# Norms over heads and the memory's norm moved inside the q/k/v products, the opening reordered, sine tables moved to GpSimd

## The diff under test

A new function, `qkv_normed`, replaces `qkv_products` and the `grouped_norm` stage behind it in three places (both cross attentions, the differential attention); in the cross attention it also takes in the memory's norm. Squares of a unit (two tiles of features) are taken on ScalarE when the unit has been copied out; the sum of a unit is multiplied one unit later on TensorE; q's roots are taken at the fifth tile, k's at the ninth; the inverses are split in two halves and spread by products in the fp32r format from the seventh tile on. In the cross attention VectorE adds the two halves of a unit's squares first, so that a unit takes one pick product instead of two. The opening loads x and the first gain first, and turns only that gain before the first products; other rows follow at its end. The tables of the second block's mixer are built by GpSimd. The differential attention's alibi table, on GpSimd as before, is now built beside the products. In the sparse attention, the weight splits run three tiles ahead.

```diff
-        stage(core, pe=pe, act=act, dve=dve, uses=len(order))
+        stage(core, pe=pe, act=act, dve=dve, pool=beside.tables_pool if beside else None, uses=len(order))
...
-            core.hi(e, core.taken + WS_BUFS)
+            core.hi(e, core.taken + (1 if opening else WS_BUFS))
...
-            core.lo(e, core.taken + WS_BUFS)
+            core.lo(e, core.taken + (1 if opening else WS_BUFS))
...
     norm_stage(core, core.x, core.XS, at_col("norm_xattn_2", 8 * layer), 0, extra_sp=sp)
 
-    def sp(e):
-        e.wait_ge(*mem_landed.at(0))
-    stage(core, sp=sp)
     qk = a(0, 16 * T).rearrange("p (n t) -> p n t", t=T)
     vN = a(4096, TT * D).rearrange("p (t d) -> p t d", t=TT)
     oT = a(6144, 8 * T).rearrange("p (n t) -> p n t", t=T)
     SCR = 8192
-    with core.scoped("memory_split", [P, 2, KD, T], F32R) as MS:
-        norm_stage(core, mem, MS, at_col("norm_mem_2", 8 * layer), 0)
-        qkv_products(core, core.XS, MS, qk, vN, None)
 
     def gain(j):
         which, r = at_col("xa_q_gain_2" if j < 8 else "xa_k_gain_2", 2 * layer)
         return core.cols[:, which, r + j % 2:r + j % 2 + 1]
 
-    gpe, gact, gdve = grouped_norm(core, qk, 16, MD, "norm_xattn", gain, SCR)
-    stage(core, pe=gpe, act=gact, dve=gdve)
+    def mem_gain(k):
+        which, r = at_col("norm_mem_2", 8 * layer + k)
+        return core.cols[:, which, r:r + 1]
+
+    with core.scoped("memory_split", [P, 2, KD, T], F32R) as MS:
+        qkv_normed(core, 1, gain, qk, vN, (mem, MS, mem_gain, mem_landed))
...
+def qkv_normed(core, per_unit, gain, qk, vN, memory=None, lead=None, pool=None):
...
+    SUMS, SPREAD = 6, (7, 7, 7, 2, 7, 2, 3, 6)
+    v_bank = lambda half, tt: 4 * (1 - half) + tt
+    mem, MS, mem_gain, mem_landed = memory or (None, core.XS, None, None)
+
+    def pe(e):
+        def pick(u):
+            cols = slice(u // 4 * T, u // 4 * T + T)
+            if u == 0 and memory:
+                e.wait_ge(*mem_split.at(4))
+            if u == 4:
+                e.wait_ge(*roots.at(1))
+            if one:
+                e.wait_ge(*halves_added.at(u + 1))
+                first = u % 4 + 1
+                last = nc.tensor.matmul(ps[0:R, SUMS, cols], c("pick_all")[:, PICK - first:PICK - first + R],
+                                        both[:, u % 2, :], start=(u % 4 == 0), stop=(u % 4 == 3))
+            else:
+                e.wait_ge(*squares.at(u + 1))
+                first = 2 * (u % 4)
+                for t in range(2):
+                    last = nc.tensor.matmul(ps[32 * t:32 * t + 32, SUMS, cols],
+                                            c("pick")[:, PICK - first:PICK - first + 32],
+                                            sq[:, u % 2, t * T:(t + 1) * T], start=(u % 4 == 0), stop=(u % 4 == 3))
+            last.then_inc(*sums.up())
...
+        def spread_unit(j):
...
+            for t in range(2):
+                m = j % 4 if one else 2 * (j % 4) + t
+                last = nc.tensor.matmul(ps[:, SPREAD[j], t * T:(t + 1) * T], spreader[0:2 * R, m * P:(m + 1) * P],
+                                        split[0:2 * R, :], start=True, stop=True)
+            last.then_inc(*spread.up())
...
+        for u in range(8):
+            w = core.weights(e, t0 + u)
+            xs = core.XS if u < 4 else MS
+            if u >= 2:
+                e.wait_ge(*freed.at(u - 1))
+            if u == 4 and memory:
+                e.wait_ge(*mem_split.at(4))
+            for t in range(2):
+                for k in range(KD):
+                    last = wide_product(core, ps[:, 2 * (u % 2) + t, :], w, (ALL, k, slice(t * P, (t + 1) * P)),
+                                        xs, k, k == 0, k == KD - 1)
+            core.fill(last, bank=True, tile=True)
+            if u == 0 and memory:
+                for tt in range(TT):
+                    e.wait_ge(*mem_scaled.at(tt + 1))
+                    for k in range(KD):
+                        last = nc.tensor.transpose(ps[:, 4 + k // 2, k % 2 * T + tt * P:k % 2 * T + (tt + 1) * P],
+                                                   mem[:, tt, k * P:(k + 1) * P], c("ident"))
+                        if tt == TT - 1 and k % 2 == 1:
+                            last.then_inc(*mem_turned.up())
+            if u == 2 and memory:
+                pick(0)
+            if u >= (2 if memory else 1):
+                pick(u - 1)
+            if u >= 6:
+                spread_unit(u - 6)
...
+            if i == 0:
+                pick(7)
+                spread_unit(2)
+                spread_unit(3)
+            if i == 2:
+                for j in (4, 5, 6, 7):
+                    spread_unit(j)
...
+        for i in range(12):
+            if i < 8:
+                core.wait_bank(e, i)
+                if i >= 2:
+                    e.wait_ge(*freed.at(i - 1))
+                nc.scalar.activation(two(low[:, i % 2, :]), ps[:, 2 * (i % 2):2 * (i % 2) + 2, T:2 * T], ACT.Copy)\
+                    .then_inc(*low_kept.up())
+            if i == 4:
+                e.wait_ge(*sums.at(4))
+                nc.scalar.activation(root, ps[0:R, SUMS, 0:T], ACT.Sqrt, bias=eps(E_EPS256 if one else E_EPS64, R))\
+                    .then_inc(*roots.up())
+            if i == 8:
+                e.wait_ge(*sums.at(8))
+                nc.scalar.activation(root, ps[0:R, SUMS, T:2 * T], ACT.Sqrt, scale=1.0 / size, bias=eps(E_EPS, R))\
+                    .then_inc(*roots.up())
+            core.hi(e, min(t0 + i + 1 + WS_BUFS, t0 + 13))
+            if i < 8:
+                e.wait_ge(*freed.at(i + 1))
+                if i >= 2:
+                    e.wait_ge(*(halves_added if one else sums).at(i - 1))
+                nc.scalar.activation(sq[:, i % 2, :], flat(qk[:, 2 * i:2 * i + 2, :]), ACT.Square).then_inc(*squares.up())
...
+        def invert(phase):
+            e.wait_ge(*roots.at(phase + 1))
+            core.link(e, "dve", V.reciprocal(inv, root))
+            if phase:
+                e.wait_ge(*spread.at(4))
+            core.link(e, "dve", V.tensor_copy(split[0:R, :], inv))
+            V.tensor_tensor(split[R:2 * R, :], inv, split[0:R, :].bitcast(F32), ALU.subtract)\
+                .then_inc(*inverse_.up())
+
+        def apply(j):
+            e.wait_ge(*spread.at(j + 1))
+            if one:
+                for t in range(2):
+                    last = V.scalar_tensor_tensor(qk[:, 2 * j + t, :], qk[:, 2 * j + t, :], gain(2 * j + t),
+                                                  ps[:, SPREAD[j], t * T:(t + 1) * T], ALU.mult, ALU.mult)
+            else:
+                last = V.scalar_tensor_tensor(flat(qk[:, 2 * j:2 * j + 2, :]), flat(qk[:, 2 * j:2 * j + 2, :]),
+                                              gain(2 * j), ps[:, SPREAD[j], :], ALU.mult, ALU.mult)
+            last.then_inc(*normed.up())
...
+        for i in range(12):
+            if i < 8:
+                e.wait_ge(*low_kept.at(i + 1))
+                V.tensor_tensor(qk[:, 2 * i:2 * i + 2, :], ps[:, 2 * (i % 2):2 * (i % 2) + 2, 0:T], two(low[:, i % 2, :]),
+                                ALU.add).then_inc(*freed.up())
+            if i == 10:
+                for j in (4, 5, 6, 7):
+                    apply(j)
+            core.lo(e, min(t0 + i + 1 + WS_BUFS, t0 + 13))
+            if i < 8 and one:
+                e.wait_ge(*squares.at(i + 1))
+                if i >= 2:
+                    e.wait_ge(*sums.at(i - 1))
+                V.tensor_tensor(both[:, i % 2, :], sq[:, i % 2, 0:T], sq[:, i % 2, T:2 * T], ALU.add)\
+                    .then_inc(*halves_added.up())
...
+            if i in (4, 8):
+                invert(i // 4 - 1)
+            if i in (6, 7):
+                apply(i - 6)
+            if i == 8:
+                apply(2)
+                apply(3)
+    stage(core, pe=pe, act=act, dve=dve, pool=pool, uses=12)
...
-        if n == 7:
-            link = self.core.link
-            link(e, "dve", self.core.nc.vector.memset(self.COS[:, :, 0:1], 1.0))
-            link(e, "dve", self.core.nc.vector.memset(self.SIN[:, :, 0:1], 0.0))
-            self.double(e, 1, 0, ST)
-            self.double(e, 2, 0, ST)
...
+    def tables_pool(self, e):
...
+                tt(x1, COS[:, :, 0:level], qc, ALU.mult)
+                tt(x2, SIN[:, :, 0:level], qs, ALU.mult)
+                tt(COS[:, :, level:2 * level], x1, x2, ALU.subtract)
+                tt(x1, COS[:, :, 0:level], qs, ALU.mult)
+                tt(x2, SIN[:, :, 0:level], qc, ALU.mult)
+                tt(SIN[:, :, level:2 * level], x1, x2, ALU.add)
...
+            e.wait_ge(*self.rows_cleared.at(1))
+            e.dma_start(*loads[0][0]).then_inc(*self.gain_landed.up(16))
+            e.dma_start(relb[:, :], w["rel_bias"]).then_inc(*self.rows_landed.up(16))
             core.held_from = WS_BUFS
             core.issue(e, WS_BUFS)
-            e.dma_start(relb[:, :], w["rel_bias"]).then_inc(*self.rows_landed.up(16))
-            e.wait_ge(*self.rows_cleared.at(1))
```

(163 more changed lines are left out.)

69 lines of the change are left out of this document (35 added, 34 removed).

## The program it belongs to

```
def memory_cross_attention(h, mem_n, w_q, w_kv, q_gain, k_gain, w_o):      # twice, 4 heads of 256
    q = rms_norm_2((h @ w_q).reshape(b, t, MEM_HEADS, MEM_HEAD_DIM), q_gain)
    k, v = jnp.split(mem_n @ w_kv, 2, axis=-1)                             # mem_n = rms_norm_2(mem, norm_mem[l])
    k = rms_norm_2(k.reshape(b, m, MEM_HEADS, MEM_HEAD_DIM), k_gain)
    p = jax.nn.softmax(jnp.einsum('bthd,bmhd->bhtm', q, k) * MEM_HEAD_DIM ** -0.5, axis=-1)
    ...
def diff_attention(h, w_qkv, q_gain, k_gain, ...):                         # once, 16 groups of 64 in q and in k
    q, k, v = jnp.split(h @ w_qkv, 3, axis=-1)
    q = rms_norm_2(q.reshape(b, t, DIFF_HEADS, 2, DIFF_HEAD_DIM), q_gain)
    k = rms_norm_2(k.reshape(b, t, DIFF_HEADS, 2, DIFF_HEAD_DIM), k_gain)
```

## Baseline

| | before |
|---|---|
| median of 3 runs | 2938.03 us (2933.53 to 2938.49) |
| profiled execution | 2930.94 us, span 2929.1 us |
| TensorE busy | 2601.7 us (89%) |
| VectorE busy | 1915.5 us (65%) |
| ScalarE busy | 1515.6 us (52%) |
| GpSimd busy | 90.4 us (3%) |
| mean granted TensorE clock | 0.937 of full |

### Profiler output for the unedited kernel

One profiled execution on the slowest core, in us unless ns is written; L12 is line 12 of the kernel. 1 busy time (PEld: TensorE's weight loads), 2 busy tenths in 40 slices (PEclk: granted clock), 3 DMA queues, 4 the chain that ended last, 5 costly groups with the idle time before them and its releaser, 6 DMA issues. The chain is left out here.

```text
span 2929.1 us, 37611 instructions
## 1 busy us (share of the span) xinstructions
PE 2601.7 (89%) x13581; PEld 2117.6 (72%) x13582; DVE 1915.5 (65%) x2368; ACT 1515.6 (52%) x1875; POOL 90.4 (3%) x115
## 2 busy tenths in 40 slices
PE   6889887997869698998978879998998999999998
PEld 5678765776765486887757657777887777777777
DVE  4555545796668544555455459885454889888888
ACT  3544335443221343444444347774443777777776
POOL 0000011000143000000100000000000000000000
PEclk9999988998887898999989879999998999999999
DMA  8346512455200541464414239995554899999996
GB/s 276 133 153 191 164 58 94 144 179 164 68 2 1 201 158 58 159 198 147 144 40 147 72 115 365 327 361 188 183 182 152 313 319 348 330 357 330 358 328 225
DMA packets 333583, 566.24 MB, mean 193 GB/s; under 512 B 21929, under 2 KB 126712, under 8 KB 333080
## 3 DMA queue, kind: packets, MB, share of 16 engines
q1 hardware_dynamic: 333464, 564.59, 56.9%
HBM read 561.19 MB, written 6.50 MB: 194 GB/s over the span
## 5 line engine op out<-in xcount | busy, mean ns | idle before, releaser
L1240 DVE TENSOR_TENSOR weights_split<-ring,weights_split 128x1024 fp32r<-128x1024 f32 x676 | 819.3, 1224 | 266.5 <-ACT weights_split L1235 229.2
L1315 PE MATMUL ps<-weights_split,expert_split 128*128 128x512 f32 x3864 | 914.6, 394 | 25.9 <-DVE expert_split L1411 17.7
L1235 ACT ACTIVATE weights_split<-ring 128x1024 fp32r<-128x1024 f32 x676 | 715.3, 1061 | 353.1 <-PE ps L1315 341.8
L1315 PEld LDWEIGHTS ps<-weights_split,expert_split 128*128 128x128 f32 x3864 | 722.3, 189 | 193.2 <-DVE weights_split L1240 38.2
L289 DVE TENSOR_TENSOR weights_split<-ring,weights_split 128x2048 fp32r<-128x2048 f32 x182 | 413.4, 2272 | 418.0 <-ACT weights_split L280 417.4
L280 ACT ACTIVATE weights_split<-ring 128x2048 fp32r<-128x2048 f32 x182 | 345.0, 1896 | 436.4 <-PE ps L460 259.0
L459 PE MATMUL ps<-normed_split,weights_split 128*128 128x512 f32 x1248 | 446.4, 400 | 25.5 <-PEq L342 25.1
L460 PE MATMUL ps<-normed_split,weights_split 128*128 128x256 f32 x1248 | 353.7, 283 | 0.0
L459 PEld LDWEIGHTS ps<-normed_split,weights_split 128*128 128x128 f32 x1248 | 239.6, 192 | 82.1 <-issue 27.5
L365 PE MATMUL ps<-weights_split,hidden_split 128*128 128x512 f32 x1032 | 244.4, 393 | 17.4 <-DVE weights_split L289 9.3
L460 PEld LDWEIGHTS ps<-normed_split,weights_split 128*128 128x128 f32 x1248 | 239.9, 192 | 1.4
(11 more groups left out here) (393 smaller groups left out, 2339.0 us busy)
## 6 DMA issues: line engine op xcount, KB each, us to landing
ring<-moe_w_gate SPq DMA_DIRECT2D x112, 1024.0 KB, 5.2
ring<-moe_w_up SPq DMA_DIRECT2D x112, 1024.0 KB, 5.3
ring<-moe_w_down SPq DMA_DIRECT2D x112, 1024.0 KB, 5.2
ring<-mlp_w_up SPq DMA_DIRECT2D x32, 1024.0 KB, 5.5
ring<-mlp_w_down SPq DMA_DIRECT2D x32, 1024.0 KB, 5.0
ring<-xa_w_kv SPq DMA_DIRECT2D x16, 1024.0 KB, 5.2
ring<-moba_w_qkv SPq DMA_DIRECT2D x12, 1024.0 KB, 12.2
ring<-da_w_qkv SPq DMA_DIRECT2D x12, 1024.0 KB, 5.2
```

Source lines behind the costliest of these rows:

```text
L1235: nc.scalar.activation(split_piece(p, 0), ring_piece(p), ACT.Copy).then_inc(high.sem, 1)
L1240: nc.vector.tensor_tensor(split_piece(p, 1), ring_piece(p), split_piece(p, 0).bitcast(F32), ALU.subtract)\
L1315: last = nc.tensor.matmul(ps[:, banks[half][tt], :], stationary(s, k, tt), split_piece(p, i)[:, kk * NW:(kk + 1) * NW], start=(opens and n ...
```

## Timing with the edit

Change in run time: -3.0%.

The changed kernel takes 2846.47 us in the median of four runs (2841.58 to 2856.49) against 2938.26 us before (2933.53 to 2943.28). The ratio is 0.9699, 95% interval 0.9665 to 0.9733: 78 to 98 us less, 92 us by the medians. The two profiled executions lie 81.2 us apart (spans of 2929.1 and 2847.9 us); the profiled one of before was 7 us faster than its median and that of the changed kernel 3 us slower than its own, so the traces place 81 us where the medians say 92.

A forecast was written before the change was run, and what follows sets the result against it. TensorE was taken to set the pace in the q/k/v stages (busy 51.29 of 52 us), with serial norms behind. 96 - 30 - 9 = 57; 2938 - 57 - 8 - 5 = 2868 us, eight times in ten between 2845 and 2894.

The forecast's parts named there:

- the work that came back: Norm work returning inside the q/k/v products: about 10 us a stage, 30 us in all, plus 9 us of waiting.
- the opening: Kernel start: waiting for one gain, not all parameter rows, brings the first product about 8 us ahead of 29.29 us.
- The stretches taken away: Three norms over heads behind q/k/v and two memory norms no longer hold up what follows: 76 + 20 = 96 us.
- The stalls: New q/k/v stages: squares, sums, roots and reciprocal queue ahead of weight splits; 3 us a stage, 9 us.
- the forecast's strongest way to slower: Every late square holds the weight split behind it, 36 tiles 3 us longer each: 108 us, about 2967 us; slower 0.04.
- The transposes of the memory: Memory's transposes, returning inside the products: put at 4 us.
- the spreads: Products in the new q/k/v stages that spread the inverses, in the faster format: put at 2 us a stage.
- A pick: About 0.47 us each at full clock; 16 in the differential stage (7.5 us), 8 in each memory stage (3.7 us).
- Tables, earlier splits and clock: Tables leaving a crowded VectorE for GpSimd, earlier splits and a warmer clock: put together at 5 us.
- the fear that GpSimd would slow VectorE: While building the tables, slow GpSimd may slow VectorE beside it; no separate size given.

## Review

### Why the prediction was right, and where its sizes were off

The forecast was 2868 us, 70 us less, for the right reason; 92 us less were measured, 2846 us, 1.5 us inside the lower end of its range. Two of its terms missed in opposite directions, the work that came back, 11.5 us cheaper than put, and the opening, 4 us less won; that the time still fell inside the range is in part luck, as with the opening as forecast it would have been some 2842 us, below it.

**The stretches taken away: right.** They were put at 96 us: three stages of norms over heads and two of memory norm, in which the attention or the products behind couldn't start. Between the two traces they gave 97.9 us, of which 70.5 us are left when the work that came back is paid. This is the main cause of the outcome, and it was shown by putting those stages back and leaving all other parts changed: the kernel then took 2919.6 us instead of 2846.5 us, 73 us of the 92. The rival that the separate stages were only slow in themselves, with their products in the slow format at a granted clock of 0.70 to 0.79 (a mix of 2.4 and 1.2 GHz: in the first, 1.00 over the sums and 0.50 over the spreads), falls: with the stages kept apart but the spreads made cheap, the kernel took 2900.9 us, so the format of the spreads alone gives 19 us. Of the other 54 us, the memory norms among them, the products that sum over a head stayed in the slow format, 7.2, 8.9 and 7.2 us in the three stages; had they cost nothing, they could have given some 23 us by this estimate, and the other 31 us need the overlap.

**The work that came back: mis-sized.** It was put at 30 us of TensorE time and 9 us of stalls; it measured 27.5 us together. The stalls are the step that failed. No product within the three new stages waits for another engine. With the squares put ahead of the weight splits the stages lost 6 us in all, and TensorE did wait for VectorE's split, 1.4 or 1.5 us a stage, so the late place of the squares is why there are no stalls at all; but the forecast's strongest way to slower, a split held up by 3 us on each of 36 tiles, was far off: even with the squares ahead all 36 together lose 6 us. Within the 30 us the terms erred both ways. The transposes of the memory took 1.7 us a stage and not 4, the spreads 2.2 to 2.7 us and not 2. A pick, a product that sums the squares of a head, costs about 0.7 us with its seams and not 0.47, but in the differential attention two picks that write different groups of 32 rows run side by side (four records in 0.63 us), so sixteen cost about 6 us and not 7.5. In a cross attention 1.7 us, 2.7 us and eight picks add up to the 9.8 us by which its products grew. That TensorE time is what the returned work costs is shown in the differential attention: with each pick doubled, TensorE's time in the seam between two units grew from 0.63 to 1.05 us and the stage by 3.3 us, eight times that. In the cross attentions it is argued from the waits and this sum; there the doubled picks ran side by side and added only 0.3 us.

The Trainium skill, "TensorEngine Tiling (Array Packing)", section "Key Properties", says that different tiles can execute weight loads and products in parallel; the trace of the kernel with each pick doubled agrees, with 0.63 us for four records against 0.62 us for two where each pick is done once.

**The opening: mis-sized.** It was said that the first product would come 8 us earlier, since it waits for one gain only. It came 4.5 us earlier, at 24.82 us. What was left out is that the stage ends with its last engine: the late parameters were through at 21.44 us, but SyncE was issuing five weight tiles until 24.31 us. With these issues moved into the next stage the first product came at 21.62 us, 7.7 us earlier than before; but then weights landed late, and 4.9 us were left of 6.8 by the end of that stage's splits.

**Tables, earlier splits and clock: mis-sized.** Put at 5 us together, with the fear that GpSimd would slow VectorE. The tables alone are worth some 7 us: the mlp beside which they are built shortened by 6.7 or 6.8 us in the changed kernel and in three others that have them on GpSimd, and not at all when only they were put back on VectorE. The earlier splits and whatever the granted clock did up to there varied too much to size: that stretch lost 2.7 us in the changed kernel's trace and gained 5 to 6 us in three of the four others that were compared and have the same work there. The part of it that holds the sparse attention, in which the splits come earlier, was 2.0 to 6.5 us shorter than before in all five; that the earlier splits did this was not tested by itself.

Between the 81 us of the two traces and the 92 us of the medians lie 11 us, and they belong to the executions that were profiled: that of before was 7 us faster than its median, that of the changed kernel 3 us slower.

### What to carry to other kernels

A stage of small dependent steps behind a stage that TensorE fills was worth some seven tenths of its length here, once its work went into the seams of the products: of 98 us taken away 27.5 us came back. What has to be right is the order within each queue: what feeds the next tile goes ahead of what is needed one unit later, and a stall shows at once as a wait of TensorE in the waits of that stage. Making the separate stage cheaper first, by its spreads, is tempting and gave only a quarter; and when a stage seems done early but doesn't end, look at the engine that only issues transfers.

### What the runs showed of the hardware

Two f32 products of 32 columns that write different groups of 32 rows of a bank ran side by side: four records in 0.63 us against two in 0.62 us, and eight in 1.05 us where two pairs had to share one group. Eight products added in this way cost a stage 0.3 us.

SyncE was held longer by the issue of a transfer while others were still on their way. From the changed kernel's opening:

```profile
2.71 1.12 SPq L258 DMA_DIRECT2D ring<-moba_w_qkv  x2
3.87 6.71 SPq L2861 DMA_DIRECT2D rows<-ln_mlp  x1
```

Two weight tiles took 1.12 us to issue, but the one parameter row asked for behind them 6.71 us. Of the five tiles issued from 15.37 us on, 8.94 us together, the first three took 0.40, 0.58 and 1.25 us and the last two 3.15 and 3.39 us, close to the 3.0 us from one landing to the next. A stage that ends with issues ends when they are through, not when the engines that compute are.

GpSimd did slow VectorE while it built the tables. The split of one weight tile on VectorE, between 551 and 676 us in the changed kernel (first) and in the kernel with the tables back on VectorE, where GpSimd does nothing in that stretch, and between 1100 and 1400 us of the changed kernel, where GpSimd is nearly idle (count, then ns least, median, most):

```profile
L287 DVE TENSOR_TENSOR weights_split<-ring,weights_split x22: 2291/2478/3386, 551.7 to 671.6; 128x2048 fp32r<-128x2048 f32 x22
...
L287 DVE TENSOR_TENSOR weights_split<-ring,weights_split x20: 2291/2292/2294, 557.9 to 670.7; 128x2048 fp32r<-128x2048 f32 x20
...
L287 DVE TENSOR_TENSOR weights_split<-ring,weights_split x46: 2281/2292/2293, 1109.0 to 1393.0; 128x2048 fp32r<-128x2048 f32 x46
```

The median rose from 2.29 to 2.48 us and the longest split took 3.39 us; the mlp was still 6.7 us shorter, as VectorE had been relieved of 23 us in 125. The Trainium skill, "SBUF — State Buffer", section "SBUF: two separate sides", says that VectorE and GpSimd share a port pair that one instruction holds for its whole length; the trace agrees in so far as single splits were held up by up to 1.1 us and others not at all.
